# Delta-net stage: state scaling started by the last mask, the first pair's norm sums in four banks, most first convolution taps on ScalarE

### Which function is being tuned?

```python
proj = xn @ w_in                                   # q, k, v, z of 8 heads
qkv = silu(causal_conv(proj[:, :3072], conv_w))    # 4 taps
q = q * rsqrt(sum(q * q) + EPS) * DK ** -0.5
k = k * rsqrt(sum(k * k) + EPS)
# per chunk: triangular solve, then
o = (q * exp(G)) @ S + ((q @ k.T) * decay) @ u
S = exp(g_last) * S + (k * exp(g_last - G)).T @ u  # 8 sample states are scaled and updated
o = rms_norm(o, onorm) * silu(z)
h = h + o @ w_out
```

### What does the change do?

- GpSimd's state scaling waits for the pair's last mask, in all four pairs, and stands ahead of the copies of the convolution tails.
- The first pair's four norm sums go to four banks that are idle then, and no longer wait for the evacuations of the projection banks; the second unit of the next pair's projection no longer waits for the logarithms. ScalarE's order around them is changed, with a SiLU table load placed earlier.
- The first tap of the convolution (a scaled copy) is made on ScalarE for units 3 to 5 of the first pair and for all six units of the others; VectorE adds the other three.

```diff
...
@@ -263,6 +263,18 @@
         LATE = {"norm": 1, "kv": 1, "KQ": 2}
         EVACUATED = ({"KQ": 2, 2: 3, 4: 4, 6: 5}, {"kv": 0, "KQ": 1, 1: 2, 3: 3, 5: 4, 6: 5})
         CONVOLVED = {1: 0, 2: 1, 3: 2, 4: 3, 6: 4, "ws": 5}
+
+        def sum_bank(p, a, j):
+
+            return PB[j] if p else (YB, CB)[a][j]
+
+        def first_on_act(p, i):
+
+            return p > 0 or i > 2
+
+        def taps_before(p, i):
+
+            return 6 * p + i - 3
 
         TURNED = 5
 
@@ -424,10 +436,7 @@
             def decay(p, a):
                 pool.wait_ge(s["Sd_in"], 32 * p + 32)
                 pool.wait_ge(s["decays_out"], 3)
-                if p + 1 < PAIRS:
-                    pool.wait_ge(s["conv_done"], 6 * (p + 1) + 6)
-                else:
-                    pool.wait_ge(s["ws_kept"], 2 * p + 2)
+                pool.wait_ge(s["masked"], 6 * p + LEVELS - 1)
                 if p:
                     pool.wait_ge(s["S_stored"], 48 * p)
                 P.tensor_tensor(Sn[:, a], Sd[:, a], eLast[:, 2:, 2 * p + a:2 * p + a + 1].broadcast_to([128, DEC_BATCH, DK]), ALU.mult).then_inc(s["Sn_decayed"], 1)
@@ -442,10 +451,10 @@
             tails(0)
             for p in range(PAIRS):
                 more = p + 1 < PAIRS
+                decay(p, 0)
+                decay(p, 1)
                 if more:
                     tails(p + 1)
-                decay(p, 0)
-                decay(p, 1)
                 for a in range(2):
                     spread(p, a)
 
@@ -480,6 +489,14 @@
                 else:
                     A.copy(ozT[:, 2 * p + a, :], src[:, 0:T_ALL]).then_inc(s["z_kept"], 1)
 
+            def first_tap(p, i):
+                a, j = UNITS[i]
+                act.wait_ge(s["rows_kept"], 2 * p + 2)
+                act.wait_ge(s["proj_kept"], 12 * p + 2 * i + 2)
+                if p:
+                    act.wait_ge(s["silued"], 4 * (p - 1) + 2 * a + 2)
+                A.activation(acc[:, a, j, 0:ACC_COLS], cin[:, a, j, 0:ACC_COLS], ACT.Copy, scale=cw[:, a, j, 0:1]).then_inc(s["first_tap"], 1)
+
             def silu_z(p):
                 z = ozT[:, 2 * p:2 * p + 2, :]
                 act.wait_ge(s["z_kept"], 2 * p + 2)
@@ -497,7 +514,7 @@
                 for a in range(2):
                     for j in range(2):
                         act.wait_ge(s["sums2"], 4 * p + 2 * a + j + 1)
-                        A.activation(rn[:, a, j, :], PB[j][:, 0:T_ALL], ACT.Ln, bias=small[:, 0:1]).then_inc(s["logs2"], 1)
+                        A.activation(rn[:, a, j, :], sum_bank(p, a, j)[:, 0:T_ALL], ACT.Ln, bias=small[:, 0:1]).then_inc(s["logs2"], 1)
 
             def head_logs(p):
                 for a in range(2):
@@ -576,18 +593,23 @@
             act.wait_ge(s["soft_in"], 1)
             A.activation(gt[:], gt[:], ACT.Ln).then_inc(s["soft_out"], 1)
             evacuate(0, 3)
+            first_tap(0, 3)
             evacuate(0, 4)
+            first_tap(0, 4)
             act.wait_ge(s["decays_in"], 1)
             A.activation(eG[:], G[:], ACT.Exp).then_inc(s["decays_out"], 1)
             A.activation(eL[:], eL[:], ACT.Exp).then_inc(s["decays_out"], 1)
             A.activation(eLast[:], eLast[:], ACT.Exp).then_inc(s["decays_out"], 1)
-            for i in range(5, 8):
-                evacuate(0, i)
+            A.preload_act_table_set("silu_and_others")
+            evacuate(0, 5)
+            first_tap(0, 5)
+            evacuate(0, 6)
             silu_qkv(0, 0)
+            evacuate(0, 7)
+            silu_qkv(0, 1)
             silu_z(0)
-            silu_qkv(0, 1)
+            A.preload_act_table_set("natural_log_exp_and_others")
             evacuate(1, 0)
-            A.preload_act_table_set("natural_log_exp_and_others")
             logs(0)
             roots(0)
             decays(0)
@@ -610,6 +632,10 @@
                         keep_ends(p)
                     if more and n in done:
                         evacuate(p + 1, done[n])
+                    if more and n in CONVOLVED:
+                        first_tap(p + 1, CONVOLVED[n])
+                if more:
+                    first_tap(p + 1, CONVOLVED["ws"])
                 if p:
                     silu_z(p)
                 if more:
@@ -716,7 +742,9 @@
                 dve.wait_ge(s["proj_kept"], 12 * p + 2 * i + 2)
                 if p:
                     dve.wait_ge(s["silued"], 4 * (p - 1) + 2 * a + 2)
-                for tap in range(CONV_W):
+                if first_on_act(p, i):
+                    dve.wait_ge(s["first_tap"], taps_before(p, i) + 1)
+                for tap in range(1 if first_on_act(p, i) else 0, CONV_W):
                     src = cin[:, a, j, tap:tap + ACC_COLS]
                     if tap == 0:
                         ins = V.tensor_scalar(acc[:, a, j, 0:ACC_COLS], src, cw[:, a, j, 0:1], None, ALU.mult)
@@ -971,10 +999,10 @@
                     pe.wait_ge(s["xT_scaled"], 1 if lo == 0 else 2)
                 if lo == 0:
                     pe.wait_ge(slot_in[j], 16 * p + 16)
-                    if p and (i or p > 1):
+                    if p > 1:
                         pe.wait_ge(s["logs2"], 4 * p)
-                    elif p:
-                        pe.wait_ge(s["z_kept"], 1)
+                    elif p and i < 2:
+                        pe.wait_ge(s["z_kept"], i + 1)
                     if p == PAIRS - 1 and j == 3:
                         pe.wait_ge(s["logs2"], 4 * p + 3 + a)
                     if i > 1:
@@ -995,17 +1023,15 @@
             def norm_sums(p, a):
                 pe.wait_ge(s["squares2"], 2 * p + a + 1)
                 for j in range(2):
-                    if a:
+                    if p == 0:
+                        pe.wait_ge(s["rows_T_kept"], 1)
+                    elif a:
                         pe.wait_ge(s["logs2"], 4 * p + j + 1)
                     elif p == PAIRS - 1:
                         pe.wait_ge(s["proj_kept"], 12 * p + 10 + 2 * j)
-                    elif p:
+                    else:
                         pe.wait_ge(s["z_kept"], 2 * p + j + 1)
-                    elif j:
-                        pe.wait_ge(s["z_kept"], 2)
-                    else:
-                        pe.wait_ge(s["proj_kept"], 14)
-                    T.matmul(PB[j][:, 0:T_ALL], ones[:, :], qk2[:, a, j, :], start=True, stop=True).then_inc(s["sums2"], 1)
+                    T.matmul(sum_bank(p, a, j)[:, 0:T_ALL], ones[:, :], qk2[:, a, j, :], start=True, stop=True).then_inc(s["sums2"], 1)
 
             def head_sums(p):
                 for a in range(2):
```

More of the change, by code:

```diff
@@ L234, in gdn_phase @@
             "idle_set warm x_in0 x_in1 x_in2 ident_in gain_in consts_in own_in onorm_in ab_in squares roots diag_made rstd_made xT_made xT_kept raw_half xT_scaled ab_made exp_in exp_out soft_in soft_out gates_made sums_made "
-            "decays_in decays_out q_in k_in v_in z_in st_loaded st_T proj proj_kept z_kept prior_kept rows_kept ends_copied conv_done silued squares2 sums2 logs2 roots2 kT_made "
+            "decays_in decays_out q_in k_in v_in z_in st_loaded st_T proj proj_kept z_kept first_tap prior_kept rows_kept ends_copied conv_done silued squares2 sums2 logs2 roots2 kT_made "
             "rows_T rows_T_kept rows_stored rows_in eGB_made D_in D_made kb_made kv_T kv_kept KQ_made kqd_made masked T_kept U_kept Y_made Y_kept TU_made "
```

### Where does the old version spend its time?

How to read it: one execution, slowest core, us unless ns; L and a number is a source line. 1 busy time by engine, 2 the same in 40 slices (tenths; PEclk the granted TensorE clock), 3 DMA queues, 4 the chain that set the end, 5 groups by cost and what they waited for, 6 DMA issues and landing times. The chain is left out here.

```text
span 1490.0 us, 19977 instructions
## 1 busy us (share of the span) xinstructions
PE 1452.6 (97%) x7519; PEld 718.2 (48%) x7519; DVE 633.5 (43%) x1658; ACT 287.2 (19%) x754; POOL 75.8 (5%) x124
## 2 busy tenths in 40 slices
PE   9999999999999999999999998899999999999997
PEld 8787877666333333333334445657333333333332
DVE  3676577446234234333344235735233333423424
ACT  2534244222101101001001004524010100100102
POOL 0010101020000000000000000001000000000000
PEclk9999999999999999999999999999999999999999
DMA  7423324678999999999999127785999999999995
GB/s 228 148 92 103 120 77 146 260 263 316 430 431 431 428 431 431 430 429 426 427 426 351 36 110 274 266 344 222 416 429 430 430 430 431 431 430 426 426 426 229
DMA packets 101791, 484.52 MB, mean 325 GB/s; under 512 B 16442, under 2 KB 51166, under 8 KB 67922
## 3 DMA queue, kind: packets, MB, share of 16 engines
q1 hardware_dynamic: 97058, 478.77, 79.0%
q0 software_dynamic: 4320, 4.42, 0.8%
q10 hardware_dynamic: 336, 0.27, 0.1%
HBM read 483.77 MB, written 10.97 MB: 332 GB/s over the span
## 5 line engine op out<-in xcount | busy, mean ns | idle before, releaser
L2604 PE MATMUL moe_ps_up<-slots,moe_xrT 128*64 128x512 f32 x1024 | 226.8, 595 | 2.7 <-DMA slots<-in_w_up_e_dram 2.7
L2604 PE MATMUL moe_ps_gate<-slots,moe_xrT 128*64 128x512 f32 x1024 | 228.5, 596 | 0.7 <-DMA slots<-in_w_gate_e_dram 0.7
L2631 PE MATMUL moe_ps_y<-slots,router_inputs 128*64 128x512 f32 x960 | 212.6, 595 | 0.0
L2604 PEld LDWEIGHTS moe_ps_up<-slots,moe_xrT 128*64 128x64 f32 x1024 | 72.1, 137 | 153.1 <-issue 141.0
L983 PE MATMUL gdn_bank<-gdn_xT,slots 128*128 128x288 f32 x512 | 136.3, 410 | 0.7 <-ACT slots L500 0.7
L2604 PEld LDWEIGHTS moe_ps_gate<-slots,moe_xrT 128*64 128x64 f32 x1024 | 70.4, 137 | 130.4 <-issue 129.2
L2466 DVE TENSOR_TENSOR resid<-resid,moe_ps_x 128x512 f32<-128x512 f32 x60 | 41.3, 688 | 215.9 <-PE moe_ps_x L2647 215.9
L2631 PEld LDWEIGHTS moe_ps_y<-slots,router_inputs 128*64 128x64 f32 x960 | 66.2, 137 | 125.0 <-issue 124.6
L2435 DVE TENSOR_TENSOR router_inputs<-router_inputs,moe_ps_up 128x512 f32<-128x512 f32 x32 | 22.0, 688 | 225.8 <-PE moe_ps_up L2604 225.8
L2240 ACT ACTIVATE moe_xrT<-moe_ps_x,router_inputs 128x128 f32<-128x128 f32 x128 | 36.6, 368 | 364.8 <-PE moe_ps_x L2585 349.2
L983 PEld LDWEIGHTS gdn_bank<-gdn_xT,slots 128*128 128x128 f32 x512 | 92.5, 190 | 22.8 <-issue 1.1
(11 more groups left out here) (511 smaller groups left out, 1750.3 us busy)
## 6 DMA issues: line engine op xcount, KB each, us to landing
slots<-in_w_gate_e_dram SPq DMA_DIRECT2D x40, 2048.0 KB, 22.1
slots<-in_w_up_e_dram SPq DMA_DIRECT2D x40, 2048.0 KB, 21.9
slots<-in_w_down_e_dram SPq DMA_DIRECT2D x40, 2048.0 KB, 24.5
slots<-in_w_gate_e_dram SPq DMA_DIRECT2D x48, 1024.0 KB, 26.5
slots<-in_w_up_e_dram SPq DMA_DIRECT2D x48, 1024.0 KB, 26.8
slots<-in_w_down_e_dram SPq DMA_DIRECT2D x48, 1024.0 KB, 26.5
slots<-in_w_in_a_dram SPq DMA_DIRECT2D x16, 1024.0 KB, 5.6
slots<-in_w_kv_dram SPq DMA_DIRECT2D x4, 2048.0 KB, 18.4
```

The lines of the kernel that those rows point to most:

```text
L2604: last = T.matmul(ps[64 * e:64 * e + 64, :], xgT[:, k, 64 * e:64 * e + 64], slots[:, slot[2 * n + e], 512 * k:512 * k + 512], start=(k == ...
L2631: last = T.matmul(ps_y[64 * e:64 * e + 64, h, :], hidT[:, k, 64 * e:64 * e + 64], slots[:, slot[4 + e], 1024 * k + 512 * h:1024 * k + 512 ...
```

### How long did it take before?

| | |
|---|---|
| median of 3 runs | 1494.12 us (1491.22 to 1495.13) |
| profiled execution | 1491.87 us, span 1490.0 us |
| TensorE busy | 1452.6 us (97%) |
| VectorE busy | 633.5 us (43%) |
| ScalarE busy | 287.2 us (19%) |
| GpSimd busy | 75.8 us (5%) |
| DMA | mean 325 GB/s |

### Did it help?

About level: a run takes 0.37% more time than it did.

| | before | after |
|---|---|---|
| median of 20 runs each | 1490.78 us (1488.53 to 1495.13) | 1495.62 us (1493.59 to 1501.72) |
| ratio | 1 | 1.0037, 95% interval 1.0029 to 1.0045 |
| span of the profiled execution | 1490.0 us | 1496.4 us |
| VectorE / ScalarE busy | 633.5 / 287.2 us | 624.3 / 296.8 us |

The change makes the kernel 4.8 us slower by the medians. VectorE has 9.2 us less work (2.8 us of this came with the scaling alone, see the experiments) and ScalarE 9.6 us more; TensorE, which bounds the phase, lost time.

A forecast was written before the change was run, and what follows sets the result against it. TensorE was taken to bound the delta-net phase, its saved idle time passed on whole to the expert stage. Terms 2.5 + 1.5 + 0.5 to 1 + 1, about 5.5 us, gave 1488.5 us, range 1485.0 to 1492.0.

The forecast's parts named there:

- The first pair: First pair's norm sums: four banks and earlier activations run them back to back, next projection starts near 56.9; 2.5 us.
- The third pair: End of third pair: state scaling started at the last mask saves 1.5 us of TensorE's wait, perhaps 1 us of slowed clock.
- The first taps: Convolutions: 21 of 24 taps moved take 7.5 us off VectorE; 0.07 us in each of 15 levels, 1 us.
- strongest way to the other side: Levels: taps delay Y copies, early scaling slows vector updates; 0.5 us for each of 15 levels, near 1496 us; slower: 0.05.

### Why was the prediction wrong?

The prediction was 1488.5 us, faster; the kernel went from 1490.78 to 1495.62 us, a ratio of 1.0037 (1.0029 to 1.0045). The 1488.5 fits 5.5 us taken off the first three runs' median of 1494.12; taken off the 1490.78 of all 20 it would have been 1485.3.

**The main cause: one tap stood in the wrong place of ScalarE's queue.** In the last inversion level ScalarE was given the evacuation of unit 5 (the copy out of PSUM) and then the first tap of unit 4, both of the next pair. That evacuation cannot start before TensorE has projected unit 5, and in the second and third pair the last piece of that projection comes after the products for W. VectorE reached the convolution of unit 4 before that and waited 5.36 us for its first tap; the copy of W that TensorE needs next stood behind this convolution in VectorE's own queue, so TensorE stood still for 3.36 and 3.37 us. In the first pair the last piece of unit 5 runs ahead of the W products, and the same order cost no wait there. With only these two calls exchanged, and everything else of the change kept, both waits were gone and the kernel took 1485.28 us, a ratio of 0.9961 (0.9947 to 0.9975): 6.1 us faster than the kernel before, timed again at 1491.37. With the taps alone put into the kernel before, in the change's order, the two waits appeared by themselves, and it took 1499.67 us, a ratio of 1.0057 (1.0041 to 1.0074).

**What the wait cost beyond itself.** Against the kernel with the order mended, the second pair lasted 72.95 instead of 66.55 us and the third 64.76 instead of 59.78, from one chain's first transpose to the next. That is 6.4 and 5.0 us, 11.4 together, of which 6.7 are TensorE's two waits. The other 4.6 fit the slower clock. After the first wait the granted clock was 0.50 for 3.8 us and averaged 0.68 for 4 more; after the second it averaged 0.73 and 0.85 over 8 us. Taken as lost time of a TensorE that is busy throughout, these stretches come to 3.2 and 1.7 us (an estimate); missing are 3.0 and 1.6. With the order mended no wait stood there and the clock stayed at 1.00.

**The first pair: right.** It was forecast that four banks and an earlier SiLU would let TensorE's norm sums run back to back and give 2.5 us. The stretch up to the first chain became 2.88 us shorter (42.83 to 39.95), and 2.87 with no first tap on ScalarE; the banks and ScalarE's order were not measured apart from each other.

**The third pair: right.** It was forecast that moving GpSimd's scaling away from VectorE's squares would bring back 1.5 us of TensorE's wait and up to 1 us of clock. With the scaling moved alone the wait fell from 2.33 to 0.93 us, the granted clock over ten us around it was 1.00 where it had been 0.83, the way to the expert stage became 2.65 us shorter, and the ratio was 0.9980 (0.9971 to 0.9990). In the kernel before, two squares of VectorE ran beside the scaling, that of the next pair's q and k (128x576) and that of the output (128x288). The first of them, and the second instruction of the scaling:

```profile
240.44 1.80 DVE L729 TENSOR_TENSOR slots<-gdn_qkv 128x576 f32<-128x576 f32 x1
...
241.59 2.42 POOL L433 TENSOR_TENSOR slots<-slots,gdn_eLast 128x1024 f32<-128x1024 f32 x1
```

The scaling's two instructions ran to 241.6 and 244.0 us; the first square ended at 242.2, and the second began at 242.7 and ended at 244.3, each 0.3 to 0.6 us after GpSimd was done, as if it had waited for it. The Trainium skill says the same in "SBUF — State Buffer", section "SBUF: two separate sides": an instruction of VectorE with two SBUF inputs and one of GpSimd that reads SBUF exclude each other for the whole instruction. The trace agrees: the second square took 1.68 us beside the scaling, 0.46 without it.

**The first taps: the step that failed.** The forecast gave them a gain of 0.07 us in each of 15 levels, 1 us in all, and put the wait for a tap at nothing with the sentence that ScalarE has room for them. Room was the wrong question. ScalarE was busy 20% of the whole span after the change, and 41% of the stretch from 60 to 250 us, where 18 of the 21 taps stand; it had room there too, and the loss came from what the tap had to queue behind. The prediction's strongest way to the other side did look at ScalarE's queue, but at the wrong neighbour: it let the taps delay the copies of Y and the early scaling slow VectorE's updates, 0.5 us in each of 15 levels, and ended near 1496 us. That this figure lies beside the measured 1495.62 is luck. The first pair's chain, with taps and early scaling in place and no such wait, became shorter, 60.68 us where it was 61.16; the loss lay in two places, where a tap stood behind an evacuation and TensorE waited 3.4 us each time. The benefit was also smaller than forecast: with the taps well placed the way to the expert stage was 0.65 us shorter than with all taps on VectorE, and the timed medians (1485.28 and 1485.36 us) do not separate the two.

**The sum.** The terms other than the taps came to 4.5 to 5 us; the change without the taps was 6.0 us faster by the medians (ratio 0.9970, 0.9959 to 0.9982, which is 2.7 to 6.1 us) and 5.5 in its profile. With the two calls exchanged the parts measured in the profiles are 2.88, 2.65 and 0.65 us, together 6.2 against the 5.5 forecast. So the sum would have held but for the queue, which cost 11.4.

### What carries over to other kernels?

When a piece of work moves to an idle engine, its busy share tells little: write down what stands ahead of it in that engine's queue, what each of those waits for, and what stands behind its consumer in the consumer's queue. Here the tap's input was ready a level early, its engine was idle for 6 us, and still a filler, a piece of the next pair's projection put there to use TensorE's idle time, became the thing that VectorE and then TensorE itself waited for. Before the change the same filler stood there, nothing on the chain queued behind its evacuation, and TensorE waited at most 0.3 us for that copy.

### What did the runs show of the hardware?

Two waits of nearly the same length were followed by different clocks. In the second pair TensorE stood still for 3.36 us; the granted clock averaged 0.92 during the wait and was 0.50 (1.2 GHz) for the 3.8 us behind it. In the third pair it stood still for 3.37 us; the clock was 1.00 (2.4 GHz) to the end of the wait and averaged 0.73 over the next 4 us. The first 16 products behind the wait took 1.08 us in the second pair and 0.65 in the third, where before the change they took 0.65 as well. The third pair after the change, and its first products behind the wait:

```profile
core 0: us, PE busy (x) PEld busy (x) DVE busy (x) ACT busy (x) POOL busy (x), PEclk, DMA share, GB/s
236.00:241.00 5.00, 1.73 (x8) 1.01 (x6) 2.12 (x6) 3.21 (x6) 0.62 (x4) 1.00 0.40 117
241.00:245.00 4.00, 3.91 (x49) 2.81 (x50) 3.43 (x11) 1.03 (x3) 0.00 (x0) 0.73 1.00 399
245.00:249.00 4.00, 4.00 (x33) 3.52 (x33) 1.94 (x6) 2.31 (x3) 1.44 (x2) 0.85 1.05 379
...
241.09 0.65 PE L1179 MATMUL gdn_bank<-slots,gdn_WQ 128*32 128x128 f32 x16 [3.37 <-DVE gdn_WQ L910]
```

The scaled copy of 128x312 elements takes ScalarE longer than VectorE. The group of ScalarE, 20 to 245 us, after the change (count, busy us, mean ns, idle before):

```profile
L498 ACT ACTIVATE slots<-slots,gdn_cw 128x312 f32<-128x312 f32 x21 | 11.4, 560 | 0.8 <-DVE slots L734 0.5
```

That is 560 ns, against 358 ns for the same tap on VectorE before.
